# Differential attention: normalising the head output without dividing by the softmax sum, with the mix two tiles behind the scores

### What does this kernel compute?

```python
# layer 1 of 2 (layer 0: neighbourhood attention); each is followed by a hierarchical MoE, 16 experts, top 2
def differential_attention(h, w_qkv, w_o, q_g, k_g, lq1, lk1, lq2, lk2, subln_g, rel_bias, lambda_init):
    ...                                   # q, k normed, 8 heads x 2 halves of 64; v of 128 per head
    lam = exp(sum(lq1 * lk1)) - exp(sum(lq2 * lk2)) + lambda_init
    def one_block(i):                     # a block of 128 of the 512 queries
        s = einsum('bhcqd,bhckd->bhcqk', qb, k) * scale + bias[None, :, None]
        p = softmax(s, axis=-1)
        a = p[:, :, 0] - lam * p[:, :, 1]
        return einsum('bhqk,bhkd->bqhd', a, v)
    ...
    o = _rms_norm(o, subln_g) * (1.0 - lambda_init)   # over the 128 columns of a head, eps 1e-6
    return o.reshape(b, t, d) @ w_o
```

### What does the change do?

The matrices are mixed as exp0 + c exp1, with c = -lambda sum0 / sum1, in both kernels. Before, the product with the values was then multiplied by 1 / sum0. Now it is left as it is: a root mean square norm cancels a factor per row, up to its eps, so eps is multiplied by sum0 squared (GpSimd, two small operations, and a third that adds it to the sum of squares), and the factor of the mean over 128 columns goes into eps and into the gain. ScalarE squares straight from the PSUM bank, and the last multiplication reads the bank too, which is therefore free for a later head only when that is done. Coefficients are made for two tiles at once, and mix, transposition and product with the values stand one tile later in the order than before.

```diff
...
@@ -293,7 +293,6 @@
         na_pT = work[:, 2560:5120].rearrange("p (h n) -> p h n", h=2)
         df_pT = work[:, 0:1024].rearrange("p (u n) -> p u n", u=2)
         o_sq = work[:, 1024:1536].rearrange("p (t n) -> p t n", t=TT)
-        o_raw = work[:, 1536:2048].rearrange("p (t n) -> p t n", t=TT)
 
         spare = h[:].rearrange("p t d -> p (t d)")
         df_s = spare.rearrange("p (t c n) -> p t c n", t=TT, c=2)
...
@@ -413,7 +412,7 @@
         scores_full, scores_taken = sem("scores_full"), sem("scores_taken")
         pT_full = [sem(f"pT_full_{n}") for n in range(2)]
         pT_taken = [sem(f"pT_taken_{n}") for n in range(2)]
-        v_full, v_taken = sem("v_full"), sem("v_taken")
+        v_full, eps_ready = sem("v_full"), sem("eps_ready")
         v_staged, probs_ready = sem("v_staged"), sem("probs_ready")
         bias_loaded = [sem(f"bias_loaded_{n}") for n in range(4)]
         bias_masked, rsum_ready = sem("bias_masked"), sem("rsum_ready")
...
@@ -668,14 +667,30 @@
                     pool.tensor_tensor(b[:, 640:896], b[:, 640:896], mask[:, 256:512], ALU.add
                                        ).then_inc(bias_masked, 1)
 
-            def sub_norm(j):
-
-                pool.wait_ge(v_taken, j + 1)
-                pool.tensor_tensor(o_sq, o_raw, o_raw, ALU.mult).then_inc(o_sq_ready, 1)
+            def squared_sums(j, m):
+
+                pool.wait_ge(exp_ready, j * 8 + (8 * PAIRS + 8))
+                link(pool.tensor_tensor(eps_of[m], sums_of[m][:, :, 0], sums_of[m][:, :, 0], ALU.mult))
+                pool.tensor_tensor(eps_of[m], eps_of[m], eps_sum, ALU.mult).then_inc(eps_ready, 1)
+
+            def sub_norm(j, m):
+
                 pool.wait_ge(o_mean_ready, j + 1)
+                pool.wait_ge(eps_ready, j + 1)
+                link(pool.tensor_tensor(om, so, eps_of[m], ALU.add))
                 pool.tensor_tensor(ro, om, half[:, 0:TT], ALU.pow).then_inc(o_root_ready, 1)
 
+            def head(j, m, first=False, second=False, staged=True):
+
+                if not first:
+                    squared_sums(j - 1, 1 - m)
+                    if not second:
+                        sub_norm(j - 2, m)
+                if staged:
+                    stage_heads(j + 2, PAIRS)
+
             link(pool.memset(half, -0.5))
+            link(pool.memset(eps_sum, P * EPS))
             pool.sem_inc(half_ready, 1)
             norm(0)
 
...
@@ -719,14 +734,19 @@
                         mask_bias(2 * i + 3, 1, i * 48 + 96)
                         stage_values(2 * i + 3, 1)
                 else:
-                    for j in range(3):
+                    for j in range(2):
                         stage_heads(j, PAIRS)
                     pool.wait_ge(qkv_ready, layer + 1)
-                    with pool.Fori(0, PAIRS - 3) as i:
-                        stage_heads(i + 3, PAIRS)
-                        sub_norm(i)
-                    for j in range(PAIRS - 3, PAIRS):
-                        sub_norm(j)
+                    head(0, 0, first=True)
+                    head(1, 1, second=True)
+                    with pool.Fori(0, PAIRS // 2 - 2) as i, seen.turns(i, PAIRS // 2 - 2, {pool_step: 4}):
+                        head(2 * i + 2, 0)
+                        head(2 * i + 3, 1)
+                    head(PAIRS - 2, 0, staged=False)
+                    head(PAIRS - 1, 1, staged=False)
+                    squared_sums(PAIRS - 1, 1)
+                    sub_norm(PAIRS - 2, 0)
+                    sub_norm(PAIRS - 1, 1)
                 norm(2 * layer + 1)
 
 
...
@@ -907,7 +927,7 @@
                     if layer == 0 and c == 1:
                         load_router(0)
                         act.wait_ge(param_loaded, 16 * N_PARAM)
-                        for n, f in ((0, -HD ** -0.5), (2, -HD ** -0.5), (4, 1.0 - LAMBDA_INIT)):
+                        for n, f in ((0, -HD ** -0.5), (2, -HD ** -0.5), (4, (1.0 - LAMBDA_INIT) * P ** 0.5)):
                             act.activation(gcol[:, n:n + 1], gcol[:, n:n + 1], ACT.Copy, scale=f).then_inc(gains_scaled, 1)
                         act.wait_ge(lam_sums, 2)
                         act.activation(lam[:, 2:4], lam[:, 0:2], ACT.Exp).then_inc(lam_exps, 1)
...
@@ -1000,6 +1020,14 @@
                     act.wait_ge(oT_full, PAIRS)
                     w_high(0, 6, 1)
                 else:
+                    def square_out(j, m, first=False):
+
+                        act.wait_ge(v_full, j + 1)
+                        if not first:
+                            act.wait_ge(o_mean_ready, j)
+                        act.activation(o_sq, bank((7, 6)[m]).rearrange("p (t n) -> p t n", t=TT), ACT.Square
+                                       ).then_inc(o_sq_ready, 1)
+
                     def copy_tile(j, t):
 
                         act.wait_ge(pT_full[0], j * TT + (4 * PAIRS + t + 1))
...
@@ -1008,19 +1036,23 @@
                     def step(j, m, first=False, second=False, last=False):
 
                         for t in range(TT):
+                            if t == 0 and not first and not second:
+                                act.wait_ge(eps_ready, j - 1)
+                            for c in range(2):
+                                act.wait_ge(scores_taken, j * 8 + (8 * PAIRS + 2 * t + c + 1))
+                                s = df_s[:, t, c, :]
+                                act.activation(s, s, ACT.Exp, bias=ntop[:, c, t:t + 1], scale=-1.0,
+                                               accum_out=sums_of[m][:, t, c:c + 1]).then_inc(exp_ready, 1)
                             if t >= 2:
                                 copy_tile(j, t - 2)
                             elif not first:
                                 copy_tile(j - 1, t + 2)
-                            if t == 3 and not first and not second:
-                                copy_oT(1, j - 2)
-                            for c in range(2):
-                                act.wait_ge(scores_taken, j * 8 + (8 * PAIRS + 2 * t + c + 1))
-                                s = df_s[:, t, c, :]
-                                act.activation(s, s, ACT.Exp, bias=ntop[:, c, t:t + 1], scale=-1.0,
-                                               accum_out=sums[:, t, c:c + 1]).then_inc(exp_ready, 1)
                             if t == 0 and not last:
                                 copy_qT(1, j + 1, 1 - m)
+                            if t == 3 and not first:
+                                if not second:
+                                    copy_oT(1, j - 2)
+                                square_out(j - 1, 1 - m, second)
                             if t == 3 and isinstance(j, int) and j == PAIRS - 2:
                                 o_half_high(1)
                             if t == 1 and last:
...
@@ -1036,6 +1068,7 @@
                     for t in range(2, TT):
                         copy_tile(PAIRS - 1, t)
                     copy_oT(1, PAIRS - 2)
+                    square_out(PAIRS - 1, 1)
                     act.wait_ge(scores_full, 16 * PAIRS)
                     w_high(1, 6, 1)
                     copy_oT(1, PAIRS - 1)
...
@@ -1336,15 +1369,18 @@
                     over_sums(PAIRS - 1, 1)
                     outputs(PAIRS - 1)
                 else:
-                    def mix(j, m, t):
-
-                        r = rsum_of[m]
-                        dve.wait_ge(exp_ready, j * 8 + (8 * PAIRS + 2 * t + 2))
-                        link(dve.reciprocal(r[:, t, :], sums[:, t, :]))
-                        link(dve.scalar_tensor_tensor(coef[:, t:t + 1], sums[:, t, 0:1], negl, r[:, t, 1:2],
+                    def factors(j, m, u):
+
+                        dve.wait_ge(exp_ready, j * 8 + (8 * PAIRS + 4 * u + 4))
+                        at = slice(2 * u, 2 * u + 2)
+                        link(dve.reciprocal(over_sum[:, at], sums_of[m][:, at, 1]))
+                        link(dve.scalar_tensor_tensor(coef[:, at], sums_of[m][:, at, 0], negl, over_sum[:, at],
                                                       ALU.mult, ALU.mult))
-                        s = df_s[:, t]
-                        dve.scalar_tensor_tensor(s[:, 0, :], s[:, 1, :], coef[:, t:t + 1], s[:, 0, :], ALU.mult,
+
+                    def mix(t):
+
+                        p = df_s[:, t]
+                        dve.scalar_tensor_tensor(p[:, 0, :], p[:, 1, :], coef[:, t:t + 1], p[:, 0, :], ALU.mult,
                                                  ALU.add).then_inc(mixed, 1)
 
                     def scores(j, m, t):
...
@@ -1356,22 +1392,17 @@
                                 df_s[:, t, c, :], bank((4, 2)[t % 2] + c), bias[:, m, a:a + SEQ], 1.0, HIGHEST,
                                 ALU.add, ALU.min, ntop[:, c, t:t + 1]).then_inc(scores_taken, 1)
 
-                    def o_first(j, m, first=False):
+                    def o_mean(j, first=False):
+                        dve.wait_ge(o_sq_ready, j + 1)
                         if not first:
```

(83 more changed lines are left out.)

### What does the profiler show before the change?

How to read it: one execution, slowest core, us unless ns; L and a number is a source line. 1 busy time by engine, 2 the same in 40 slices (tenths; PEclk the granted TensorE clock), 3 DMA queues, 4 the chain that set the end, 5 groups by cost and what they waited for, 6 DMA issues and landing times.

```text
span 1288.9 us, 16854 instructions
## 1 busy us (share of the span) xinstructions
PE 1153.5 (89%) x5788; PEld 928.6 (72%) x5788; DVE 852.5 (66%) x1021; ACT 735.9 (57%) x937; POOL 239.7 (19%) x227
## 2 busy tenths in 40 slices
PE   5999999895999999999299997888967999999991
PEld 4878766584778888888288885556866788888881
DVE  4333266535698998886633317988446998888983
ACT  4433366525487788785334325666253878787760
POOL 3503564001111110010500161222011111001102
PEclk9999999896899999999599998999968999999996
DMA  9532232174799999999421320000836999999956
GB/s 307 162 132 94 92 104 72 67 264 153 251 353 397 391 394 387 390 387 332 164 82 66 131 94 28 31 29 3 323 132 215 347 395 391 392 386 382 388 199 229
DMA packets 131571, 294.32 MB, mean 228 GB/s; under 512 B 14408, under 2 KB 20696, under 8 KB 131520
## 3 DMA queue, kind: packets, MB, share of 16 engines
q1 hardware_dynamic: 113552, 253.57, 54.7%
q10 hardware_dynamic: 10928, 22.73, 4.6%
q0 software_dynamic: 7040, 17.34, 4.1%
HBM read 278.37 MB, written 23.62 MB: 234 GB/s over the span
## 4 chain that ended last, share of the span: by engine, by line
PE 82%; DVE 7%; issue 4%; ACT 3%; DMA 3%; POOL 1%; SPq 0%; DVEq 0%; POOLq 0%; ACTq 0%
PE psum L1666 27%; PE psum L1984 27%; PE psum L2009 13%; PE psum L1969 2%; PE psum L1787 2%; PE psum L1686 1%; DVE h L1355 1%; PE psum L1759 1%; PE psum L1771 1%; PE psum L1992 1%; PE psum L1867 1%; PE psum L1640 1%; POOL ring L779 1%; PE psum L1693 1%; PE psum L1851 1%
## 5 line engine op out<-in xcount | busy, mean ns | idle before, releaser
L1984 PE MATMUL psum<-ring_rounded,work_rounded 128*128 128x512 f32 x512 | 201.3, 393 | 0.0
L1666 PE MATMUL psum<-work_rounded,hT_rounded 128*128 128x512 f32 x480 | 189.9, 396 | 1.8 <-DVE ring_rounded L1181 1.8
L1666 PE MATMUL psum<-work_rounded,h_rounded 128*128 128x512 f32 x448 | 176.3, 393 | 0.0
L1666 PE MATMUL psum<-ring_rounded,hT_rounded 128*128 128x512 f32 x416 | 163.7, 394 | 0.0
L2009 PE MATMUL psum<-down_hi_rounded,work_rounded 128*128 128x512 f32 x480 | 156.1, 396 | 0.0
L1429 DVE TENSOR_TENSOR ring_rounded<-ring,down_hi_rounded 128x2048 fp32r<-128x2048 f32 x60 | 134.8, 2289 | 31.1 <-ACT down_hi_rounded L1059 31.1
L1181 DVE TENSOR_TENSOR ring_rounded<-ring,work_rounded 128x2048 fp32r<-128x2048 f32 x30 | 68.9, 2299 | 123.4 <-ACT work_rounded L821 123.4
L1429 DVE TENSOR_TENSOR ring_rounded<-ring,h_rounded 128x2048 fp32r<-128x2048 f32 x64 | 143.8, 2289 | 0.7 <-ACT h_rounded L1059 0.7
L1429 DVE TENSOR_TENSOR ring_rounded<-ring,hT_rounded 128x2048 fp32r<-128x2048 f32 x64 | 143.8, 2286 | 0.0
L1059 ACT ACTIVATE h_rounded<-ring 128x2048 fp32r<-128x2048 f32 x64 | 119.1, 1917 | 3.6 <-DMA h_rows<-h 3.6
L821 ACT ACTIVATE work_rounded<-ring 128x2048 fp32r<-128x2048 f32 x30 | 57.3, 1915 | 107.6 <-PE psum L1666 103.5
(11 more groups left out here) (195 smaller groups left out, 2063.0 us busy)
## 6 DMA issues: line engine op xcount, KB each, us to landing
ring<-in_moe_w_gate SPq DMA_DIRECT2D x64, 1024.0 KB, 10.6
ring<-in_moe_w_up SPq DMA_DIRECT2D x64, 1024.0 KB, 12.8
ring<-in_moe_w_down SPq DMA_DIRECT2D x64, 1024.0 KB, 12.7
y_rows<-work ACTq DMA_DIRECT2D x32, 512.0 KB, 6.9
ring<-in_na_w_qkv SPq DMA_DIRECT2D x12, 1024.0 KB, 9.8
ring<-in_diff_w_qkv SPq DMA_DIRECT2D x12, 1024.0 KB, 7.9
ring<-in_na_w_o SPq DMA_DIRECT2D x4, 1024.0 KB, 6.3
h_rows<-h ACTq DMA_DIRECT2D x8, 512.0 KB, 4.9
```

The costliest lines, as they stand in the source:

```text
L1666: ins = pe.matmul(bank(b0 + t), rounded(l), rounded(r[:, k, :]), start=b == 0 and k == 0 and n == 0, stop=b == 1 and k == 3 and n == 2)
L1984: ins = pe.matmul(bank(to), rounded(l[:, k, :]), rounded(r), start=k == 0 and n == 0, stop=k == KD - 1 and n == 2)
```

### How long did it take before?

| what | value |
|---|---|
| median of 3 runs | 1292.49 us (1290.2 to 1293.25) |
| profiled execution | 1290.71 us, span 1288.9 us |
| mean granted TensorE clock | 0.95 |
| TensorE matmul busy | 1153.5 us (89%) |
| VectorE busy | 852.5 us (66%) |
| ScalarE busy | 735.9 us (57%) |
| GpSimd busy | 239.7 us (19%) |

### What was predicted before the run?

The prediction took VectorE to bound each head before, with TensorE the floor after; 1.5 us a head over some seven heads, 10.5 us, less 1.5 to 2 us given back, about 9 us off 1292.5: 1283.5 us, between 1279 and 1289.

### What happened to the run time?

The edit saved 1.3% of the run time.

The kernel after takes 1276.01 us (median of 4 runs, 1272.75 to 1277.06), the kernel before 1292.56 us in the same comparison: a ratio of 0.987 (95% interval 0.9853 to 0.9887), 16.5 us less. The profiled execution took 1277.06 us, span 1275.2 us. In a second comparison the unchanged kernel after stood at 0.9879 (0.985 to 0.9909), 14.3 us less.

A forecast was written before the change was run, and what follows sets the result against it.

The forecast's parts named there:

- the sum: Differential attention: 1.5 us saved a head, 10.5 us over some seven steady heads, 1.5 to 2 us given back, about 9 us off.
- All of the 1.6 us of removed VectorE work lies on the path: Each attention head: VectorE loses 1.6 us of multiplication, small step, reciprocals and coefficients, all counted on the path, leaving 10.9 us.
- take a wait for the exponential out of VectorE's order: Each head: mixing two tiles later removes VectorE's wait for the exponential and has the tile ready for TensorE; no separate size.
- TensorE's 11.4 us becomes the floor: Each head: with VectorE at 10.9 us of work, TensorE's 11.4 us of work sets the least time.
- a head takes 12.5 us: Steady attention head: 12.5 us instead of about 14.0 us, 1.5 us saved, over some seven heads 10.5 us.
- The allowance for imperfect packing: Each head: TensorE takes turns with VectorE and is never packed perfectly, so 12.5 us was taken above its 11.4 us.
- The start and the end give back 1.5 to 2 us: Pipeline's ends: two mixes, transposes and products remain after the last scores, VectorE has less at the start; 1.5 to 2 us lost.
- The way to the other side: Each head: small GpSimd operations before the root make VectorE wait 2.1 us; about 1298 us; slower by over 0.3%: chance 0.03.

### Why the gain was larger than predicted

The prediction was 1283.5 us (1279 to 1289), 9 us less; measured were 1276.0 us, 16.5 us less. The direction was right, and size and cause were not: for a head the sum priced only removed work, and gave the later place of the mix no term of its own.

**The main cause** is the order of VectorE's steps in the third slot of each head, which had to be right before the removed work could count. Before, the copy of the next head's keys stood ahead of a mix. VectorE waited 0.86 us for the transposed keys, the copy released GpSimd's staging, the mix then ran beside it in 1.51 us instead of 0.75, and TensorE stood idle for 1.73 us. The change puts the mix first. With these two steps alone exchanged in the kernel before it took 7.3 us less (1284.6 against 1291.9 us), about half of the gain, and with the copy alone put back ahead of the mix in the kernel after it took 1292.5 us against 1277.1 us beside it. Both figures hold more than the steady heads. Of the exchange's gain 3.4 us lie in head 0, where TensorE's clock also stayed up. Of the 13.9 us by which the traced run with the copy put back was longer from the first score to the output projection, 6.1 us lie in heads 0 and 1, where that clock fell, and 7.8 us in heads 2 to 6.

In a steady head the exchange alone took VectorE's idle time from 1.28 to 0.42 us, which is the wait for the keys, and left VectorE as busy as before (12.79 against 12.71 us), as another mix then ran for 1.49 us beside GpSimd's square. What the long mix costs by itself was not tried. The full change frees the steady heads of the wait and of every step that GpSimd lengthened: VectorE is busy 10.40 us, 2.3 us less, of which 1.6 us are removed work and about 0.7 us the long mix that is gone.

**All of the 1.6 us of removed VectorE work lies on the path, the prediction said.** This step failed. With the new arithmetic in the old order, where 0.85 of the 1.6 us is gone, the kernel took 1289.4 us, 2.4 us less; VectorE then idled 1.6 of 13.53 us in a head and TensorE still waited 1.73 us for the long mix. The work counts only once the order is right: with the order alone the kernel took 1284.3 us and VectorE was busy 12.59 of 13.20 us, and from there the rest of the change takes a head down to 12.14 us. So 7.6 us and 2.4 us apart become 14 to 16.5 us together. Part of that last step is a collision and not work: coefficients for two tiles are ready before GpSimd stages, where with the order alone one of them took 1.02 instead of 0.22 us. How the 1.06 us of a head divide between the two was not tried. The prediction also expected the later mix to take a wait for the exponential out of VectorE's order; the wait of 0.86 us that stood ahead of the long mix was for the transposed keys.

**TensorE's 11.4 us becomes the floor, and a head takes 12.5 us.** The floor was right in kind. TensorE was busy 11.68 of 12.14 us, and 0.6 us more of VectorE work per head left the head at 12.14 us. The allowance for imperfect packing was too large: 12.14 instead of 12.5 us. Over heads 2 to 6 that and the slower heads of before gave 9.3 us where 7.5 were booked.

**The start and the end give back 1.5 to 2 us.** This term was mis-sized most. The end did: from the last head's first score to the output projection 19.0 us became 20.7. The start did not give back but won: heads 0 and 1 fell from 14.21 and 14.18 us to 9.55 and 11.61, 7.2 us where the sum had 3.0. In head 0 of before TensorE waited 1.82 and 1.98 us for mixes, and its clock fell between the two waits; the kernel after has waits of 1.22 and 1.61 us there, at full clock.

**The way to the other side**, that VectorE would wait for four GpSimd operations of 1.01 us each ahead of the root, did not come about. Only the power takes 1.01 us, the others 0.2 us, so sum and power are done in 1.3 us and two scores and a mix cover them; VectorE waits for the root only behind the last scores, 2.6 us in two waits.

### What carries over to other kernels?

Before the durations of removed instructions are added up, the chain of waits of one period has to be read for what is slow there and for what an engine's next instruction waits on: the sum here missed a wait of 0.86 us and a mix at twice its usual time, both in the trace. A step that waits for another engine and releases a third is worth trying behind the work that TensorE needs next; here exchanging two steps was worth as much as the whole reordering. An engine's removed work and its collisions are to be told apart, since both show as busy time. First and last turns of a pipeline are to be read by themselves, not at the steady rate.

### What did the runs show of the hardware?

A VectorE mix with both inputs in SBUF that started 0.09 us after a GpSimd staging operation (1.05 us) took 1.51 us. In the kernel before six of the 32 mixes took 1.50 to 1.53 us, the others 0.75. A mix that starts first lets GpSimd wait instead (timelines of VectorE and of GpSimd, kernel after):

```profile
812.38 0.75 DVE L1383 SCALAR_TENSOR_TENSOR h<-h,small 128x512 f32<-128x512 f32 x1
```

```profile
812.54 1.50 POOL L649 TENSOR_TENSOR stage<-qkv,rqk 128x512 f32 x1
```

This mix started 0.16 us ahead of GpSimd's second staging operation and took 0.75 us, and that operation took 1.50 instead of 1.05 us. The scores, which read PSUM, took 0.69 us beside GpSimd. The Trainium skill, page "SBUF — State Buffer", section "Who interferes with whom", says that a VectorE instruction with two SBUF inputs contends with a GpSimd instruction that reads SBUF, and that issue order decides who waits. The durations agree with that.

TensorE's granted clock fell within the first head of the kernel before (window: us, then busy us of TensorE, its weight loads, VectorE, ScalarE and GpSimd, granted clock, DMA share, GB/s):

```profile
781.97:783.00 1.03, 1.03 (x9) 0.86 (x9) 1.03 (x3) 0.33 (x1) 0.00 (x0) 1.00 0.00 0
783.00:784.00 1.00, 1.00 (x5) 0.30 (x4) 0.96 (x5) 1.00 (x4) 0.07 (x1) 0.75 0.00 0
784.00:784.61 0.61, 0.61 (x2) 0.00 (x0) 0.61 (x1) 0.61 (x2) 0.61 (x1) 0.50 0.00 0
786.59:790.50 3.91, 3.91 (x16) 3.03 (x16) 2.21 (x7) 2.00 (x5) 0.00 (x0) 0.52 0.35 113
```

A granted clock of 0.50 is the lower of its two levels, 1.2 GHz. TensorE's two waits of that head (timeline of TensorE):

```profile
781.97 0.66 PE L1858 MATMUL psum<-cst,h 128*128 128x128 f32 x4 [1.82 <-DVE h L1347]
...
786.59 1.11 PE L1858 MATMUL psum<-cst,h 128*128 128x128 f32 x4 [1.98 <-DVE h L1347]
```

The clock fell between 783.00 and 784.00 us, behind the first wait and ahead of the second, which began at 784.61 us. The operations at the lower clock were longer: eight products with the values 1.92 us instead of 1.06, four score matmuls 1.61 instead of 1.13, four transpositions 1.11 instead of 0.66. With the two steps exchanged the same first wait of 1.82 us stood at the same place and the clock of head 0 stayed at 1.00, so neither wait explains the fall by itself, and its cause stays open. Part of what the first heads won is clock: the longer operations behind the second wait make 1.8 us (0.45 + 0.86 + 0.48). Head 0 of the kernel after has single waits of 1.22 and 1.61 us and kept 1.00. The traced run with the copy put back had waits of 3.51 and 2.47 us ahead of its stretches at 0.63 and 0.59.
